# A hybrid encoder step on one core: the first query stack in places of its own, transposes on two PSUM banks ahead of the value product, the output projection drained by halves

## The chip, the cores and the metric

The kernel runs on one core of a Trainium2 chip. The metric is the device time of one execution in microseconds (us); less is better. The engines are TensorE (PE in the profile; PEld is its weight loads), VectorE (DVE), ScalarE (ACT), GpSimd (POOL) and the sync engine SP, which issues the DMAs. Each runs its own instruction stream in order and waits on semaphores.

## The reference: what is computed

Two layers of an encoder trunk act on 1088 token rows (1024 of a prompt, 64 of a sample) of width 1024. In each layer:

```
xn  = rmsnorm(x)                      # then one input projection, 14 units of 256 columns
y_a = conv + gated linear recurrence  # width 512
y_b = attention over the 256 keys per row that an indexer picks (top-k), 4 heads
y_c = attention with two softmax maps per head, p0 - lam * p1, 4 heads, rmsnorm per head
x   = x + rmsnorm_post([y_a, y_b, y_c] @ w_out)
```

The prompt rows see the prompt's own keys up to their block; the sample rows see 1024 cached keys and their own 64. Keys, values and the recurrence's states are outputs too.

## The kernel before, in words

**Rows** are worked in nine tiles of up to 128 (`ORDER = [2, SAMPLE, 3, 0, 1, 4, 5, 6, 7]`; tile 8 is the sample). A prompt tile t sees 128(t+1) keys, the sample 1088.

**First part of a layer** (the list `FRONT`): TensorE transposes the normalized rows, multiplies by the weight units (`L1376` channels first, `L1443` token rows first for the last four units bv, bg, cv, cg) and computes the indexer's scores. Weight units come through a ring of two buffers; SP's `load_unit(u)` (L572) waits until unit u-2 is used up. VectorE finds each row's top-k threshold by a bitwise search over the scores (`count`, L1211), then writes a mask for each tile (L1277 to L1280, `sel_ready`). The keys of ck and bk go out through two staging buffers: ScalarE copies (L928), GpSimd computes the part that rounding lost (`klo_st`, L752), SP stores and crosses halves (`keys_out`, L600 and L604).

**Between the parts**: GpSimd lays out the queries of the first tile, rounded (`qc_hi`, L790) and the rest (`qc_lo`, L795) for kind C (`pad_c`), and the same for kind B (`pad_b`, L821, L826); SP crosses halves of them by small DMAs (`cross_c` L654, `cross_b` L664). In the kernel before `qc` lies on top of the scores' region `r_sc` and the masks' region `r_ix`, so GpSimd first waits for `sel_ready` of all seven scored tiles (before L762). In SP's stream these crossings stand behind the loads of the caches (L619, L620), the stores of states (L622, L624) and the stores of values (L627, L629).

**Attention** (the list `STEPS`, made by `schedule()`; every engine walks the same list): 72 units, one per tile, kind and head. For unit i:

- `("qk", i, m)`: score products into one of two PSUM slots (L1506 sample, L1510 prompt, L1513/L1516 masks); VectorE takes row maxima (L1297), ScalarE exponentials (L1045); VectorE joins the two maps (L531 to L538, `comb_ready`).
- `("tr", i, g)`: TensorE transposes up to four 128-key blocks into the one bank `tbank` (L1530); ScalarE (kind C) or VectorE (kind B) copies them out (`evac_pT`, L515, L517). A tile has one group g for t up to 3, two for t = 4 to 7, three for the sample.
- `("pv", i)`: the value product from `pT` into `obank` (L1547); VectorE divides (`divide`, L552, L556).
- `("ytr", n)` after a tile's last head: transposes of the gated output through the same `tbank` (L1557), copied out by ScalarE (L1059).
- `("proj", n, q)`: a quarter of the output projection of tile n (L1579), placed as filler in later units; two banks `mixb`. After the fourth quarter `("square", n)`: ScalarE squares and sums both banks (L1070), GpSimd makes the row scale (L865, L867). `("rows", n)`: VectorE scales from PSUM by `rso` and `gpost` into `res` (L1318), GpSimd adds `xres` (L874), SP stores y (L644) and loads the next `xres` (L638).

The order inside a unit, for a tile with several groups, is: next unit's scores, a projection quarter where there is one, the first transpose group, the value product of the unit in front, the other groups. With one group the value product comes first:

```
        if len(groups) == 1:
            steps += pv
        ...
        steps += nxt[1:] + fill + groups[:1]
        ...
        if len(groups) > 1:
            steps += pv
        steps += groups[1:]
```

Each transpose group waits for the copy of the group before it (`pe.wait_ge(t_drained, n)`), since there is one bank. The weights `w_out` are loaded over the sample's caches after the sample's last value product.

Of the kernel before, what the change touches and what calls it, by code (L numbers as in the profile page):

```python
# [6 lines left out]
P = 128  # L7
DM = 1024
# [14 lines left out]
CHALF = 32  # L23
# [62 lines left out]
def schedule():  # L86
# [43 lines left out]
    while waiting:  # L130
        f = some_proj()
        steps += f + ([("rows", f[-1][1])] if len(f) > 1 else [])
    steps.append(("ytr", NT - 1))
    waiting += [(NT - 1, q) for q in range(4)]
    while waiting:
        f = some_proj()
        steps += f + ([("rows", f[-1][1])] if len(f) > 1 else [])
# [66 lines left out]
TJOB = {k: n for n, k in enumerate([s for s in STEPS if s[0] in ("tr", "ytr")])}  # L204
# [6 lines left out]
def build(nc, x0, w_in, acst, gate_w, npost, w_out, ckT, kidxT, vcache,  # L211
# [7 lines left out]
    with ctx:  # L219
# [13 lines left out]
        def sb(name, cols, dt=f32):  # L233
# [14 lines left out]
        gpost, at_gpost = region("gpost", DM)  # L248
        xres = sb("xres", DM)
# [48 lines left out]
        kraw_st = [xres[:, b * STAGE:(b + 1) * STAGE] for b in range(2)]  # L298
        klo_st = [rounded("klo%d" % b, STAGE, at_gpost + 4 * b * STAGE) for b in range(2)]
# [14 lines left out]
        mixsq2 = mixsq.rearrange("p (s b) -> p s b", s=2)  # L314
        wg = r_res[:, :].rearrange("p (j g n) -> p j g n", j=AJ, g=2)
        res = r_res
        res2, gpost2 = (a[:, :].rearrange("p (s b) -> p s b", s=2) for a in (r_res, gpost))
# [14 lines left out]
        sso, rso = sm[:, 176:178], sm[:, 178:180]  # L332
# [28 lines left out]
        t_filled, t_drained = sem("t_filled"), sem("t_drained")  # L361
# [29 lines left out]
        yT_ready = sem("yT_ready")  # L391
        sso_ready, rso_ready, res_ready = sem("sso_ready"), sem("rso_ready"), sem("res_ready")
# [110 lines left out]

        def evac_pT(eng, copy, i, g):
# [3 lines left out]
            eng.wait_ge(t_filled, TJOB[("tr", i, g)] + 1)  # L508
# [3 lines left out]
            src = tbank.rearrange("p (c n) -> p c n", c=4)  # L512
# [5 lines left out]
            ins.then_inc(t_drained, 1)  # L518
# [21 lines left out]
        def divide(dve, i, link):  # L540
# [5 lines left out]
            if n >= 2 and kind == "C" and h == 0:  # L546
                dve.wait_ge(t_filled, TJOB[("ytr", n - 2)] + 1)
# [11 lines left out]
        for layer in range(DEPTH):  # L559
            x_from = y if layer else x0  # L560
            with nc.Block() as block:  # L561

                @block.sync
                def _(sp):
# [42 lines left out]

                    for u in range(3, len(UNITS)):
# [1064 lines left out]
```

## Time and profile before

| | us |
|---|---|
| median of 3 runs | 1873.43 (1867.35 to 1875.39) |
| the profiled execution | 1874.46 |
| its span, first to last instruction | 1872.7 |
| TensorE busy in the span | 1677.5 (90%) |
| VectorE busy | 1211.1 (65%) |
| ScalarE busy | 569.0 (30%) |
| GpSimd busy | 424.3 (23%) |

Mean granted TensorE clock 0.945 of full speed (1 is 2.4 GHz, 0.5 is 1.2 GHz). A row of a timeline gives the start in us from the span's start, the busy time in us, the engine, the line of the kernel, the operation with out<-in, the number of instructions merged, and in brackets the idle time of the engine just before with what ended it. The first layer's attention runs from about 510 to 894 us, the second's from about 1442 to 1830.

### The profile page before, as it was taken

To read this page: it belongs to the slowest core of one execution; us is meant where nothing else is said; L and a number is where in the kernel's file an instruction comes from. 1 tells how busy PE (TensorE), PEld (TensorE's weight loads), DVE (VectorE), ACT (ScalarE), POOL (GpSimd) and SP (SyncE) were. 2 spreads that over 40 slices of the span, in tenths; PEclk is the share of its full clock that TensorE was granted. 3 is DMA by queue.
4 is the path that set the end of the run, shared out by engine and by line. 5 is a ranking of instruction groups with operands and counts; after the bars stand their busy time and mean duration, and the time that the engine had idled before them with its cause. 6 is when DMAs were issued, how large, how long until landed. Compare 5 with 4: busy or idle time off the path is not lost. (4 is left out here: it accounts for less than half of the span.)

```text
span 1872.7 us, 21079 instructions
## 1 busy us (share of the span) xinstructions
PE 1677.5 (90%) x7330; PEld 1123.5 (60%) x7330; DVE 1211.1 (65%) x2510; ACT 569.0 (30%) x1111; POOL 424.3 (23%) x535
## 2 busy tenths in 40 slices
PE   6999999999487989999769999999994878899997
PEld 4566666688345456666345666667883554566663
DVE  3379999999265345665033799999992553456650
ACT  2276421200133133333022854112001331234330
POOL 2002423300113343221110033242001133432211
PEclk8999999999789989999879999999997799899998
DMA  4100011300402112110051000113004020121100
GB/s 160 48 23 23 23 46 51 113 23 34 160 1 102 30 33 62 34 35 23 34 160 49 23 23 23 45 60 104 23 34 160 1 103 29 33 62 35 34 23 34
DMA packets 39176, 99.18 MB, mean 53 GB/s; under 512 B 8672, under 2 KB 27616, under 8 KB 34720
## 3 DMA queue, kind: packets, MB, share of 16 engines
q1 hardware_dynamic: 39072, 97.85, 15.9%
q8 instruction: 59, 0.97, 0.2%
q14 instruction: 45, 0.37, 0.1%
HBM read 66.84 MB, written 18.14 MB: 45 GB/s over the span
## 5 line engine op out<-in xcount | busy, mean ns | idle before, releaser
L1376 PE MATMUL ps<-r_xn,r_w 128*128 128x384 f32 (+1 forms) x1824 | 591.0, 477 | 14.8 <-DVE r_xn L1110 11.8
L1376 PEld LDWEIGHTS ps<-r_xn,r_w 128*128 128x128 f32 x1824 | 347.8, 193 | 211.8 <-issue 25.7
L1211 DVE TENSOR_SCALAR_CACHE_REDUCE r_ix<-r_sc,smi 128x384 bf16<-128x384 f32 x434 | 405.3, 998 | 2.1
L1297 DVE TENSOR_REDUCE sm<-ps 128x1 f32<-128x384 f32 (+8 forms) x216 | 171.7, 810 | 207.4 <-PE ps L1516 129.6
L1045 ACT ACTIVATE r_sc<-ps,sm 128x384 f32<-128x384 f32 (+8 forms) x216 | 169.7, 787 | 341.0 <-DVE sm L1297 340.7
L1443 PE MATMUL ps<-r_w,r_xn 128*128 128x256 f32 (+1 forms) x1152 | 251.3, 380 | 0.0
L1443 PEld LDWEIGHTS ps<-r_w,r_xn 128*128 128x128 f32 (+1 forms) x1152 | 210.9, 184 | 40.1 <-issue 5.0
L1547 PE MATMUL ps<-r_vg,r_w 128*128 128x64 f32 (+1 forms) x1184 | 161.5, 282 | 26.7 <-DVE r_w L552 15.2
L1547 PEld LDWEIGHTS ps<-r_vg,r_w 128*128 128x128 f32 (+1 forms) x1184 | 150.0, 199 | 36.5 <-DVE r_w L515 21.6
L1530 PE MATMUL ps<-ident,r_sc 128*128 128x128 f32 (+1 forms) x720 | 121.4, 279 | 39.9 <-ACT r_w L515 17.0
L1579 PE MATMUL ps<-r_xn,r_ag 128*128 128x512 f32 (+1 forms) x288 | 146.9, 658 | 9.6 <-DVE r_res L1318 6.1
L1530 PEld LDWEIGHTS ps<-ident,r_sc 128*128 128x128 f32 (+1 forms) x720 | 85.3, 150 | 82.7 <-issue 32.6
L1579 PE MATMUL ps<-r_xn,r_vg 128*128 128x512 f32 (+1 forms) x288 | 130.7, 596 | 0.0
L1510 PE MATMUL ps<-kst_c,qc_hi 128*128 128x512 f32 (+3 forms) x192 | 82.1, 428 | 51.4 <-DMA qc_lo<-qc_lo 44.8
L552 DVE TENSOR_SCALAR r_w<-ps,sm 128x64 f32<-128x64 f32 (+1 forms) x144 | 40.0, 278 | 132.8 <-PE ps L1547 131.8
L1174 DVE SCALAR_TENSOR_TENSOR r_sc<-r_vg,sm,r_sc 128x384 f32<-128x384 f32 (+6 forms) x98 | 97.8, 998 | 30.6 <-ACT r_vg L976 25.0
L1579 PEld LDWEIGHTS ps<-r_xn,r_ag 128*128 128x128 f32 (+1 forms) x288 | 56.7, 207 | 74.4 <-issue 67.6
L976 ACT ACTIVATE r_vg<-ps 128x384 f32<-128x384 f32 (+6 forms) x112 | 88.5, 796 | 31.3 <-PE ps L1413 26.0
L1012 ACT ACTIVATE r_vg<-ps 128x512 f32<-128x512 f32 (+1 forms) x40 | 22.1, 553 | 227.0 <-PE ps L1443 227.0
L515 DVE COPY r_w<-ps 128x512 f32<-128x512 f32 (+3 forms) x112 | 59.6, 532 | 43.1 <-PE ps L1530 42.3
L1579 PEld LDWEIGHTS ps<-r_xn,r_vg 128*128 128x128 f32 (+1 forms) x288 | 51.3, 185 | 57.4 <-issue 57.1
L515 ACT COPY r_w<-ps 128x512 f32<-128x512 f32 (+3 forms) x112 | 51.6, 461 | 105.7 <-PE ps L1530 105.6
(188 smaller groups left out, 1971.0 us busy)
## 6 DMA issues: line engine op xcount, KB each, us to landing
r_w<-w_in SPq DMA_DIRECT2D x28, 1024.0 KB, 4.9
r_xn<-w_out SPq DMA_DIRECT2D x2, 4096.0 KB, 14.0
y<-r_res SPq DMA_DIRECT2D x16, 512.0 KB, 2.9
r_vg<-x SPq DMA_DIRECT2D x8, 512.0 KB, 9.8
r_xn<-ckT SPq DMA_DIRECT2D x2, 2048.0 KB, 8.1
r_xn<-vcache SPq DMA_DIRECT2D x2, 2048.0 KB, 13.8
o_v<-r_vg SPq DMA_DIRECT2D x4, 1024.0 KB, 10.5
xres<-x SPq DMA_DIRECT2D x8, 512.0 KB, 4.4
```

Source lines behind the costliest of these rows:

```text
L515: ins = copy(pT[i % 2][:, k0:k1, 0:r], src[:, 0:k1 - k0, 0:r])
L976: drains_x(nc.scalar.activation(dst, src, ACT.Relu, scale=scale), key)
L1045: ins = nc.scalar.activation(ex[2 * (i % 2) + m][0:r, 0:w], on_slot(s, w, r), ACT.Exp, bias=negm[0:r, c:c + 1], accum_out=den[0:r, c:c + 1])
L1174: ins = vec.scalar_tensor_tensor(sc[t][0:r, 0:w], src, iw[0:r, t, h:h + 1], sc[t][0:r, 0:w], ALU.mult, ALU.add)
L1211: ins = vec.tensor_scalar(unsel[t][0:rows(t), :], sc[t][0:rows(t), :], b, None, ALU.is_ge, ALU.add, accum_out=cnt[0:rows(t), c:c + 1])
L1297: vec.tensor_reduce(negm[0:r, c:c + 1], on_slot(s, w, r), X, ALU.max, negate=True)\
L1376: ins = nc.tensor.matmul(on_ring(key, cn), w[:, k, P * s + at:P * (s + 1) + at], xnT[:, k, c0:c0 + cn], start=(k == 0), stop=(k == KT - 1))
L1443: ins = nc.tensor.matmul(on_ring(key)[0:rows(t), BW * (t - t0):BW * (t - t0 + 1)], xnT[:, k, P * t:P * t + rows(t)], w[:, k, :], start=(k ...
L1510: ins = nc.tensor.matmul(out, q, kst[kind][:, h, c0:c0 + cn], start=(n2 == 0), stop=(n2 == 1 and not more))
L1530: ins = nc.tensor.transpose(tbank[0:kn, P * (k - 4 * g):P * (k - 4 * g) + r], ex[2 * (i % 2)][0:r, P * k:P * k + kn], ident[0:r, 0:r])
L1547: ins = nc.tensor.matmul(obank[0:r, :], pT[i % 2][0:kn, k, 0:r], vals, start=(k == 0), stop=(k == nk - 1))
L1579: ins = nc.tensor.matmul(mixb[0:r, part // 2, :], yk, wo[:, k, c0:c0 + BANK], start=(k == 0), stop=(k == KT - 1))
```

## The change

Four things are changed together.

1. **Query places.** Two new regions `r_q0`, `r_q1` hold `qc_hi` and `qc_lo`; the key staging buffers share them; `gpost` and `xres`, which were regions of their own, now lie in `r_ix` and `r_sc` behind what attention uses. GpSimd's `pad_c(0)` waits for the staging buffers' DMAs instead of `sel_ready`. SP issues `cross_c(0)` right after the last key piece, ahead of the weight loads of bg, cv and cg, and `cross_b(0)` ahead of the cache loads; `gpost` and the first `xres` are loaded after `sel_ready`.
2. **Transpose banks.** `tbank` becomes two banks, 6 and 3, used in turn. From the first sample score product to the sample's last transpose group only bank 6 is used, as bank 3 belongs to the sample's score slot.
3. **Order.** All groups of a unit go ahead of the value product of the unit in front; VectorE's `divide` moves behind the last group.
4. **Output projection.** `mixb` is one bank. After each half (two quarters) ScalarE copies it to `res` and squares it from there; GpSimd adds the two sums; VectorE scales `res` in place. ScalarE's copy of a tile's first half waits for the store of the tile before.

```diff
@@ schedule
-        return [("proj", n, q)] + ([("square", n)] if q == 3 else [])
+        return [("proj", n, q)] + ([("square", n, q // 2)] if q % 2 else [])
...
-        steps += nxt[1:] + fill + groups[:1]
-        if fill and fill[-1][0] == "square":
-            finish.append(fill[-1][1])
+        steps += nxt[1:] + fill + groups
+        finish += rows_of(fill)
         if len(groups) > 1:
             steps += pv
-        steps += groups[1:]
@@
+def transpose_banks():
+    samples = [i for i, (t, _, _) in enumerate(ATT) if t == SAMPLE]
+    start = STEPS.index(("qk", samples[0], 0))
+    end = max(n for n, s in enumerate(STEPS) if s[0] == "tr" and s[1] == samples[-1])
+    job, used, last = {}, [0, 0], 1
...
+        if s[0] in ("tr", "ytr"):
+            last = 0 if start <= n <= end else 1 - last
+            job[s] = (last, used[last])
+            used[last] += 1
...
@@ build
-              for b, at in (("hi", at_ix + 4 * (SCW // 2)), ("lo", at_sc + 16 * N))]
+              for b, at in (("hi", at_q0), ("lo", at_q1))]
...
+        gpost = r_ix[:, SCW // 2:SCW // 2 + DM]
+        xres = r_sc[:, 4 * N:4 * N + DM]
...
-        tbank = ps[:, 6 * BANK:7 * BANK]
+        tbank = [ps[:, b * BANK:(b + 1) * BANK] for b in (6, 3)]
...
-        mixb = ps[:, 2 * BANK:4 * BANK].rearrange("p (s b) -> p s b", s=2)
+        mixb = ps[:, 2 * BANK:3 * BANK]
@@ SP
                         if UNITS[u] == "bv":
                             keys_out("bk")
-                    for b in range(2):
-                        sp.wait_ge(klo_in[b], 16 * len(KPIECES))
-                    sp.dma_start(gpost[:, :], npost[layer]).then_inc(gpost_in, 16)
-
+                            cross_c(0)
+
+                    cross_b(0)
                     wait_ring_filled(sp, UNIT_END[UNITS[-1]])
                     sp.dma_start(kTc, ckT[layer]).then_inc(kc_in, 16)
...
-                    for b in range(2):
-                        sp.wait_ge(k_stored[b], 16 * (len(KPIECES) // 2))
-                    cross_c(0)
-                    cross_b(0)
+                    sp.wait_ge(sel_ready, len(SCORED))
+                    sp.dma_start(gpost, npost[layer]).then_inc(gpost_in, 16)
                     finish(0)
@@ GpSimd
-                    pool.wait_ge(sel_ready, len(SCORED))
+                    for b in range(2):
+                        pool.wait_ge(klo_in[b], 16 * len(KPIECES))
+                        pool.wait_ge(k_stored[b], 16 * (len(KPIECES) // 2))
                     for half in qc:
                         ins = nc.gpsimd.memset(half.bitcast(f32), 0.0)
...
-                            pool.wait_ge(sso_ready, n + 1)
+                            pool.wait_ge(sso_ready, 2 * n + 2)
+                            link(nc.gpsimd.tensor_tensor(rso[0:r, b:b + 1], sso[0:r, b, 0:1], sso[0:r, b, 1:2], ALU.add))
@@ ScalarE
-                            nc.scalar.activation(mixsq2[0:r, :, :], mixb[0:r, :, :], ACT.Square,
-                                                 accum_out=sso[0:r, n % 2:n % 2 + 1]).then_inc(sso_ready, 1)
+                            if n and half == 0:
+                                act.wait_ge(y_stored, 16 * n)
+                            part = res2[0:r, half, :]
+                            nc.scalar.activation(part, mixb[0:r, :], ACT.Copy).then_inc(mix_drained, 1)
...
+                            nc.scalar.activation(mixsq[0:r, 0:BANK], part, ACT.Square,
+                                                 accum_out=sso[0:r, n % 2, half:half + 1]).then_inc(sso_ready, 1)
@@ VectorE
-                            if g == 0 and i >= 1:
+                            if g == groups_of(i) - 1 and i >= 1:
                                 divide(dve, i - 1, link)
...
-                            vec.scalar_tensor_tensor(res2[0:r, :, :], mixb[0:r, :, :],
-                                                            rso[0:r, n % 2:n % 2 + 1], gpost2[0:r, :, :],
-                                                     ALU.mult, ALU.mult).then_inc(mix_drained, 1)
+                            vec.scalar_tensor_tensor(res[0:r, :], res[0:r, :], rso[0:r, n % 2:n % 2 + 1], gpost[0:r, :],
+                                                     ALU.mult, ALU.mult).then_inc(rows_done, 1)
@@ TensorE
+                                pe.wait_ge(t_drained[1], HELD)
...
-                            n = TJOB[s]
+                            b, n = TJOB[s]
                             if n:
-                                pe.wait_ge(t_drained, n)
+                                pe.wait_ge(t_drained[b], n)
...
-                            pe.wait_ge(t_drained, TJOB[("tr", i, groups_of(i) - 1)] + 1)
+                            for g in range(groups_of(i)):
+                                wait_t_drained(pe, ("tr", i, g))
...
+                            if part % 2 == 0 and n + part:
+                                pe.wait_ge(mix_drained, 2 * n + part // 2)
```

## Rows read from the trace of the kernel before

**Rows 1.** The page: busy us, share of the span and instructions of TensorE and its weight loads.

```profile
PE 1677.5 (90%) x7330; PEld 1123.5 (60%) x7330; DVE 1211.1 (65%) x2510; ACT 569.0 (30%) x1111; POOL 424.3 (23%) x535
```

**Rows 2.** Stages: busy us (instructions) of PE, PEld, DVE, ACT, POOL; clock; DMA share; GB/s.

```profile
500.00:525.00 25.00, 11.59 (x48) 8.16 (x48) 8.32 (x27) 7.27 (x20) 1.12 (x4) 0.58 0.42 134
```

**Rows 3.** Timeline of TensorE: last token rows and first scores, layer 1; first scores, layer 2.

```profile
379.76 107.95 PE L1443 MATMUL ps<-r_w,r_xn 128*128 128x256 f32 x494
510.23 0.66 PE L1510 MATMUL ps<-kst_c,qc_hi 128*128 128x384 f32 x1 [22.51 <-DMA qc_lo<-qc_lo]
...
1442.48 0.66 PE L1510 MATMUL ps<-kst_c,qc_hi 128*128 128x384 f32 x1 [22.30 <-DMA qc_lo<-qc_lo]
```

**Rows 4.** Timeline of SP's DMA issues, 366 to 512 us.

```profile
366.68 58.55 SPq L572 DMA_DIRECT2D r_w<-w_in  x3
...
487.75 0.33 SPq L619 DMA_DIRECT2D r_xn<-ckT  x1
...
502.50 3.80 SPq L654 DMA_DIRECT2D qc_hi<-qc_hi  x4
506.35 2.50 SPq L654 DMA_DIRECT2D qc_lo<-qc_lo  x4
```

**Rows 5.** Timeline of GpSimd, the first tile's queries, layer 1.

```profile
477.74 0.95 POOL L762 MEMSET qc_hi<- 128x1024 f32 x1 [112.23 <-DVE r_ix L1280]
...
481.49 3.11 POOL L795 TENSOR_TENSOR qc_lo<-r_qk,qc_hi 32x256 fp32r<-32x256 f32 x4
488.29 0.85 POOL L821 CAST qb_hi<-r_qk 64x256 fp32r<-64x256 f32 x2 [3.68 <-ACT r_vg L1012]
```

**Rows 6.** GpSimd by line and shape, 340 to 490 us: count, busy us, mean ns, idle before.

```profile
L752 POOL TENSOR_TENSOR klo<-xres,kst_b 64x384 fp32r<-64x384 f32 x8 | 8.0, 996 | 13.3 <-issue 9.6 <-ACT kst_b L934 3.4
...
L795 POOL TENSOR_TENSOR qc_lo<-r_qk,qc_hi 32x256 fp32r<-32x256 f32 x4 | 2.9, 720 | 0.3
```

**Rows 7.** Timeline of ScalarE: the last piece of unit bv leaves PSUM, layer 1.

```profile
393.49 0.38 ACT L1012 ACTIVATE r_vg<-ps 64x256 f32<-64x256 f32 x1 [3.00 <-PE ps L1443]
```

**Rows 8.** DMA issues, 480 to 530 us: count, KB each, median us to landing.

```profile
r_xn<-vcache SPq DMA_DIRECT2D x1, 2048.0 KB, 13.8
```

**Rows 9.** Timeline of TensorE: first sample scores; sample units of kind C and B, layer 1.

```profile
533.14 1.93 PE L1506 MATMUL ps<-r_xn,r_res 128*64 128x512 f32 x4
...
546.60 0.46 PE L1530 MATMUL ps<-ident,r_sc 64*128 64x64 f32 x4 [2.61 <-ACT r_w L515]
...
561.48 1.15 PE L1547 MATMUL ps<-r_xn,r_w 128*64 128x64 f32 x16
...
564.07 0.46 PE L1530 MATMUL ps<-ident,r_sc 64*128 64x64 f32 x4 [1.20 <-ACT r_w L515]
565.00 0.24 PE L1530 MATMUL ps<-ident,r_sc 64*64 64x64 f32 x1 [0.46 <-ACT r_w L515]
...
584.81 0.24 PE L1530 MATMUL ps<-ident,r_sc 64*64 64x64 f32 x1 [0.59 <-DVE r_w L515]
```

**Rows 10.** Stages, columns of rows 2: first sample units, tile 4, the sample stage.

```profile
545.00:555.00 10.00, 7.92 (x39) 3.79 (x39) 4.58 (x8) 3.76 (x9) 0.72 (x1) 0.83 0.01 2
735.00:745.00 10.00, 8.98 (x48) 8.04 (x47) 5.81 (x15) 1.77 (x4) 6.44 (x10) 0.66 0.37 118
541.00:595.00 54.00, 43.30 (x281) 24.89 (x280) 28.59 (x60) 17.87 (x37) 11.68 (x18) 0.94 0.04 11
```

**Rows 11.** TensorE by line, 698 to 895 us (tiles 4 to 7, layer 1), columns of rows 6.

```profile
L1530 PE MATMUL ps<-ident,r_sc 128*128 128x128 f32 x212 | 36.0, 284 | 9.5 <-DVE r_w L515 4.4 <-DVE sm L531 4.4 <-ACT r_w L515 0.5
...
L1557 PE MATMUL ps<-ident,r_w 128*128 128x128 f32 x16 | 2.6, 286 | 2.1 <-ACT r_w L515 2.1
```

**Rows 12.** Timelines of ScalarE and TensorE: the layer's end, square, copy, last projection.

```profile
907.49 1.02 ACT L1070 ACTIVATE r_w<-ps 128x1024 bf16<-128x1024 f32 x1 [20.61 <-PE ps L1579]
...
908.50 0.59 ACT L1059 ACTIVATE r_vg<-ps 128x512 f32<-128x512 f32 x1
...
910.94 6.68 PE L1579 MATMUL ps<-r_xn,r_ag 128*128 128x512 f32 x8 [3.06 <-DVE r_res L1318]
```

More of the change, by code:

```diff
@@ L101, in some_proj, with rows_of @@
         n, q = waiting.pop(0)
-        return [("proj", n, q)] + ([("square", n)] if q == 3 else [])
+        return [("proj", n, q)] + ([("square", n, q // 2)] if q % 2 else [])
+    def rows_of(f):
+        return [f[-1][1]] if f and f[-1][0] == "square" and f[-1][2] else []
     steps += qk(0)
@@ L131, in schedule @@
         f = some_proj()
-        steps += f + ([("rows", f[-1][1])] if len(f) > 1 else [])
+        steps += f + [("rows", n) for n in rows_of(f)]
     steps.append(("ytr", NT - 1))
@@ L136, in schedule @@
         f = some_proj()
-        steps += f + ([("rows", f[-1][1])] if len(f) > 1 else [])
+        steps += f + [("rows", n) for n in rows_of(f)]
     return units, steps
@@ L203 @@
 UNIT_END["ik"] = ("fm", "ik", 0, 2)
-TJOB = {k: n for n, k in enumerate([s for s in STEPS if s[0] in ("tr", "ytr")])}
+def transpose_banks():
[3 more added lines that the diff above has]
+    job, used, last = {}, [0, 0], 1
+    held = 0
+    for n, s in enumerate(STEPS):
+        if s[0] in ("tr", "ytr"):
+            last = 0 if start <= n <= end else 1 - last
+            job[s] = (last, used[last])
+            used[last] += 1
+        if n == start:
+            held = used[1]
+    return job, held
+TJOB, HELD = transpose_banks()
 def groups_of(i):
@@ L247, in build @@
         r_res, at_res = region("r_res", DM)
-        gpost, at_gpost = region("gpost", DM)
-        xres = sb("xres", DM)
+        r_q0, at_q0 = region("r_q0", DM)
+        r_q1, at_q1 = region("r_q1", DM)
         cst = sb("cst", C_N)
@@ L313, in build @@
         mixsq = r_w[:, :].bitcast(bf16)[:, 2 * (2 * NT * P + 1024 + DC):2 * (2 * NT * P + 1024 + DC) + DM]
-        mixsq2 = mixsq.rearrange("p (s b) -> p s b", s=2)
         wg = r_res[:, :].rearrange("p (j g n) -> p j g n", j=AJ, g=2)
         res = r_res
-        res2, gpost2 = (a[:, :].rearrange("p (s b) -> p s b", s=2) for a in (r_res, gpost))
+        res2 = r_res[:, :].rearrange("p (s b) -> p s b", s=2)
         ssx, rsx = sm[:, 0:NT], sm[:, 16:16 + NT]
@@ L606, in keys_out, with cross_c, cross_b @@
                                              klo_st[b][DB * g:DB * (g + 1), 0:cn].bitcast(f32)).then_inc(klo_in[b], 16)
+                    def cross_c(n):
+                        r = rows(ORDER[n])
+                        for half, ready in zip(qc, (qc_hi, qc_lo)):
+                            sp.wait_ge(ready, 4 * STACKED.index(n) + 4)
+                            for g in range(2):
+                                for m in range(2):
+                                    p0, p1 = DB * g + CHALF * m, DB * (1 - g) + CHALF * m
+                                    sp.dma_start(half[p1:p1 + CHALF, g, m, :, 0:r].bitcast(f32),
+                                                 half[p0:p0 + CHALF, g, m, :, 0:r].bitcast(f32))\
+                                      .then_inc(qc_in, 16)
+                    def cross_b(n):
+                        r = rows(ORDER[n])
+                        for half, ready in zip(qb, (qb_hi, qb_lo)):
+                            sp.wait_ge(ready, 2 * STACKED.index(n) + 2)
+                            for g in range(2):
+                                sp.dma_start(half[DB * (1 - g):DB * (2 - g), g, :, 0:r].bitcast(f32),
+                                             half[DB * g:DB * (g + 1), g, :, 0:r].bitcast(f32)).then_inc(qb_in, 16)
                     for u in range(3, len(UNITS)):
@@ L859, in _ @@
                                                         ALU.mult).then_inc(y_ready, 1)
-                        elif s[0] == "square":
+                        elif s[0] == "square" and s[2]:
                             n = s[1]
```

94 lines of the change are left out of this document (43 added, 51 removed).

## The prediction

> **What bounds the kernel now.** I read the page first: TensorE is busy 90% of the span, no other engine above 65% [rows 1]. So whatever shortens a stretch must remove idle time of TensorE or time that it spends at the slow clock, and I read next where its idle time lies: in the table by stage, then in its timeline.
>
> Three places count. The **largest** is between the token rows and the first attention scores: TensorE ends the token rows at 379.76 + 107.95 = 487.71 us and starts the scores at 510.23, after 22.51 us that end with a DMA of `qc_lo`; in the second layer it is 22.30 [rows 3]. The data is not what is late. GpSimd was let go by VectorE's last mask at 477.7 and had `qc_lo` ready at 481.49 + 3.11 = 484.6 [rows 5]; SP is late: from 487.75 it issues the cache loads and the stores of states and values, and reaches the crossing of `qc_hi` only at 502.50, that of `qc_lo` at 506.35 [rows 4]. The scores start 1.38 us after the last issue. The idle engine then starts slow: the stretch from 500 to 525 has a granted clock of 0.58 [rows 2].
>
> The **second** is tiles 4 to 7, with two transpose groups per unit: in the first layer TensorE is idle 9.5 us ahead of L1530 and 2.1 ahead of L1557 [rows 11], mostly for a copy of the one transpose bank or for a reciprocal of VectorE that stands behind such a copy. The **third** is the sample, with three groups on one bank: in a unit of kind C it waits 1.20 us for the copy of the first group and 0.46 for that of the second, although the value product (561.48 to 564.07 - 1.20 = 562.87) stands between the first two; in kind B only 0.59 is left, ahead of the third group [rows 9].
>
> **The change part by part.** The sum is made against the profiled execution, 1874.46 us (span 1872.7 and 1.8 around it), which lies 1.0 above the median of the runs.
>
> *Query places, the start.* `pad_c(0)` and `cross_c(0)` move ahead of three weight loads. On GpSimd two memsets and four casts took 481.49 - 477.74 = 3.75 us and the subtractions 3.11 [rows 5]; SP's eight DMAs 3.80 and 2.50 [rows 4]. The last key crossings are issued just ahead of 366.68 [rows 4]; with 1.4 us to land, 6.9 on GpSimd and 2.5 on SP (the `qc_hi` issues lie beside the subtractions) SP comes to the load of bg near 377.5 instead of 366.68. TensorE needs bg when bv is done, at 393.1: its last piece is copied out at 393.49 [rows 7]. Even at the 13.8 us of a cache of twice its size [rows 8] it lands at 391.3. Nothing is exposed; the cover is bv's token rows, and without them this step would cost its 11 us. cv and cg wait for used-up ring buffers anyway.
>
> Then `qc_in` is met long before 487.7, and TensorE's first score waits only for the last token rows to be copied out; GpSimd's wait for the same ends at 488.29 [rows 5]. So the scores start near 488.3: 510.23 - 488.3 = 21.9 us, and 22.30 - 0.6 = 21.7 in the second layer. ScalarE's exponentials still wait for all masks, but these are done at 477.7. **-43.6 us.** TensorE also comes in at full clock. The dip of rows 2 costs at most 25 x 0.42 = 10.5 us a layer, nearly all inside the idle time already counted, and the first units wait for a chain of VectorE and ScalarE anyway; between 0 and -4 a layer I take -1: **-2.**
>
> What is late next: `qb` and the caches. `pad_b(0)` still starts at 488.29; it has half the instructions of `pad_c(0)`, so below 4 us, and its four issues are below the 3.80 + 2.50 of eight. SP therefore gets to the caches between 492 and 496 instead of 487.75, and they land 14.2 us later (0.4 for the issue in front), at 506 to 510. The first sample scores came 533.14 - 510.23 = 22.9 us after the first scores [rows 9, 3], so they want them at 511.2. Nothing, with 1 to 5 us to spare. The loads of `gpost` and `xres` now stand behind the value stores but are first used when the first projection is done, after the sample stage and so behind 595 [rows 10]: nothing; without that cover, below 13.8 us each [rows 8].
>
> *Order and banks, the sample.* Here only one bank is used, and the value product no longer stands between the groups. The copy of the first group ends when ScalarE (VectorE for kind B) has finished the next unit's exponentials or maxima, whatever TensorE does. So TensorE waits through the time that the value product filled, and the value product, 562.87 - 561.48 = 1.39 us, comes on top behind the third group. Eight units: 8 x 1.39 = 11.1 us a layer; the first carries a shorter product, which I neglect. **+22.2 us.** Were the product hidden again, 0.
>
> The longer gaps also touch the clock. A gap of 2.61 us came before a granted clock of 0.83 over 10 us [rows 9, 10], a loss of 1.7; gaps of 1.20 + 0.46 in a unit mostly left it alone, as the mean of 0.94 over the stage shows. With the change each unit of kind C has 1.20 + 1.39 + 0.46 = 3.05 us of gaps, kind B 1.98. From 0 to 8 x 1.7 = 13.6 a layer I take 2.5, half of the three further C units: **+5.**
>
> *Order and banks, tiles 4 to 7.* Two groups on two banks wait for no copy between them, and the value product behind them covers both copies. VectorE reaches its reciprocal earlier, since the copies don't wait for the second group. Idle 9.5 + 2.1 = 11.6 a layer goes [rows 11]: **-23.2**, between 0 (the wait returns at L1547) and this; I take the full end because the second bank is free for a whole unit. The clock fell once a layer in these tiles, 10 us at 0.66 after such gaps [rows 10], a loss of 3.4; I take 2 of it: **-4.** One-group tiles keep their order.
>
> *Projection by halves.* ScalarE's 1.02 becomes two copies of 128x512 at 0.59 [rows 12] and two squares of half size, some 1.5 us more a tile, in-order ahead of its transposes' copies. In tiles 4 to 7 the second bank covers that; in one-group tiles the value product waits for such a copy. From 0 to 18 x 1.5 = 27 I take **+4**. GpSimd gets one small addition per tile, on no path but the last. At a layer's end TensorE waited 3.06 us for square, row scale and VectorE's product [rows 12]; now for one copy, one square and the copy of L1557, about 1.8, and the second half of the last tile waits for a store that is issued while the first half runs. I take 2 a layer: **-4.**
>
> Sum: -43.6 - 2 + 22.2 + 5 - 23.2 - 4 + 4 - 4 = -45.6, so 1874.46 - 45.6 = **1829 us**.
>
> **The rivals.** *Sample at the slow clock (slower).* The gaps drop the clock to 1.2 GHz through the whole sample stage. It has 43.3 us of busy TensorE in 54 at a clock of 0.94 [rows 10]; at 0.5 that is 43.3 x 0.88 = 38 more a layer, 76 for the 5 that I counted: 1900. It decides the sign from a mean clock of about 0.6 there. For it: the dip of 0.83. Against: it came back to full speed within that window, with gaps at every unit. Chance 0.04. The Trainium skill, "TensorE: Matmul & The Clock Gate", Part 1, says that the slow rate is the default state and that activity releases it, so the page speaks against longer gaps; it does not say that this stage falls for good.
>
> *Caches late.* If the queries of kind B take SP to 500, the sample waits up to 6 us a layer: 1841. For it: the margin of 1 to 5. Chance 0.12.
>
> *Tiles 4 to 7 gain nothing.* ScalarE's longer stint or VectorE's later `divide` turns the waits into waits at L1547: 1829 + 27 + 4 = 1860. Chance 0.12.
>
> *The early queries don't start attention early*, because some other wait holds the first scores until SP is through: 1829 + 44 = 1873. I find no such wait. Chance 0.04.
>
> *GpSimd is held up beside VectorE.* Its ten instructions now run while VectorE counts. In rows, the key subtractions beside the counts took 996 ns for 384 columns, 2.6 ns each, and `qc_lo` without them 720 for 256, 2.8 [rows 6]: no slowing. Were all twice as long, bg would land up to 5 us late a layer: 1839. Chance 0.04. [...]
>
> **How the numbers follow.** The forecast has 0.64. The low end takes the start's whole clock gain (-6 more), no clock loss in the sample (-5) and half of its product hidden (-12): 1806. The high end takes the sample's full clock loss (13.6 x 2 - 5 = 22): 1851, with late caches 1855. From 1806 to 1855 lie the forecast, late caches and the held-up GpSimd: 0.80. A measurement of this kernel can tell about 0.5% from no change, 9.4 us. Below 1864 lie all but the slow sample, the start that stays and a part of the third rival: faster 0.91, same 0.05, slower 0.04.
>
> **What would show it.** In the changed profile the first L1510 row starts near 488 with no DMA as releaser, its pair in the second layer near 22 us earlier relative to the token rows; the sample's groups stand one behind the other with gaps of 2.6 and 0.5 us; L1530's idle time in tiles 4 to 7 falls below 2 us, and no new idle time at L1547 takes its place; L1506's first row has no wait for ckT or vcache. Wrong would be a mean clock below 0.8 in the sample stage, or L1547 waiting for L515 in tiles 4 to 7.

## The result and the profile after

The changed kernel takes **1855.67 us** (median of 14 runs, 1848.93 to 1863.77) against 1872.09 for the kernel before beside it: a ratio of 0.9916, interval 0.9899 to 0.9933. It is faster, by 16 us and not by the 43 forecast, and lies just above the range. Its profiled execution took 1851.8 us (span 1850.0), so profile against profile the change brought 22.7 us.

The table gives TensorE's stages in us, layer 1 / layer 2, each worked out as the difference of two start or end times in TensorE's timeline. "Sample" runs from the first sample score to the last third transpose group, "one-group tiles" from the first projection to the first score of tile 4, "tiles 4 to 7" to the last value product.

| stage | before | after | sum of both layers | forecast |
|---|---|---|---|---|
| token rows' end to first score | 22.51 / 22.30 | 0.72 / 0.73 | -43.4 | -43.6 |
| first score to first sample score | 22.91 / 25.10 | 23.52 / 23.52 | -1.0 | -2 |
| sample | 61.60 / 62.60 | 79.94 / 73.21 | +28.9 | +27.2 with the next |
| to the first projection | 15.90 / 16.76 | 18.63 / 19.32 | +5.3 | in the row above |
| one-group tiles | 87.67 / 87.08 | 93.06 / 92.89 | +11.2 | +4 |
| tiles 4 to 7 | 195.35 / 195.10 | 187.46 / 187.47 | -15.5 | -27.2 |
| last projections | 34.27 / 34.16 | 31.89 / 31.87 | -4.7 | -4 |

With some 4 us less in the stretches up to the token rows this adds to the difference of the two profiles. The start came to the microsecond; the loss is in the other rows.

The busy line of the page after, which answers to [rows 1]: TensorE is as busy as before, in a shorter span. ScalarE has 22 us and 72 instructions more, the projection halves.

```profile
PE 1683.9 (91%) x7330; PEld 1131.7 (61%) x7330; DVE 1207.0 (65%) x2510; ACT 590.8 (32%) x1183; POOL 427.0 (23%) x553
```

TensorE's timeline at the first scores of both layers, against [rows 3]; the bracket is the idle time ahead and what ended it. No DMA releases them any more.

```profile
487.41 0.41 PE L1548 MATMUL ps<-kst_c,qc_hi 128*128 128x384 f32 x1 [0.72 <-issue]
...
1411.91 0.41 PE L1548 MATMUL ps<-kst_c,qc_hi 128*128 128x384 f32 x1 [0.73 <-issue]
```

SP's issues, against [rows 4]: the crossings are issued some 111 us before the scores want them, and the caches leave at 490.9 and 491.5, 3 us later than before. TensorE's row of the first sample score, behind them here, has no wait.

```profile
374.21 2.41 SPq L654 DMA_DIRECT2D qc_lo<-qc_lo  x4
376.66 0.58 SPq L610 DMA_DIRECT2D r_w<-w_in  x1
...
490.88 0.58 SPq L677 DMA_DIRECT2D r_xn<-ckT  x1
491.51 0.45 SPq L678 DMA_DIRECT2D r_xn<-vcache  x1
...
510.93 1.07 PE L1544 MATMUL ps<-r_xn,r_res 128*64 128x512 f32 x2
```

TensorE's timeline in the sample, against [rows 9]: a unit of kind C, one of kind B, and the first projection. The gaps are 2.53 + 0.46 and 1.32 + 0.52 us, near the 3.05 and 1.98 forecast. The last row is an unforeseen one: the output weights are late by 2.32 us (3.03 in layer 2), where the kernel before waited 1.29 and 2.17.

```profile
546.08 0.46 PE L1568 MATMUL ps<-ident,r_sc 64*128 64x64 f32 x4 [2.53 <-ACT r_w L553]
547.00 0.31 PE L1568 MATMUL ps<-ident,r_sc 64*64 64x64 f32 x1 [0.46 <-ACT r_w L553]
...
566.78 0.46 PE L1568 MATMUL ps<-ident,r_sc 64*128 64x64 f32 x4 [1.32 <-DVE r_w L553]
567.76 0.31 PE L1568 MATMUL ps<-ident,r_sc 64*64 64x64 f32 x1 [0.52 <-DVE r_w L553]
...
609.50 2.90 PE L1620 MATMUL ps<-r_xn,r_ag 128*128 128x512 f32 x3 [2.32 <-DMA r_xn<-w_out]
```

TensorE by line from 698 to 907 us (tiles 4 to 7 and the first of the last projections), against [rows 11]: busy us and mean ns of one, then the idle time ahead and its releasers. The transposes no longer wait for a copy of their bank. They still wait 7.4 us for VectorE's reciprocal (`sm`, L569), where they waited 4.4 for it before: part of the waiting for copies has become waiting for the reciprocal. In all TensorE is idle for 8.3 us in these tiles of a layer, where it was idle for 13.3, and busy for 179.1 us, where it was busy for 181.9.

```profile
L1586 PE MATMUL ps<-r_vg,r_w 128*128 128x64 f32 x432 | 53.8, 275 | 2.5 <-DVE r_w L590 2.5
...
L1568 PE MATMUL ps<-ident,r_sc 128*128 128x128 f32 x214 | 30.1, 278 | 7.4 <-DVE sm L569 7.4
```

What makes that reciprocal late is seen in the timelines of VectorE, GpSimd and TensorE around 737 us. First VectorE:

```profile
735.22 1.28 DVE L1356 SCALAR_TENSOR_TENSOR r_res<-r_res,sm,r_ix 128x1024 f32<-128x1024 f32 x1
...
737.52 1.48 DVE L594 SCALAR_TENSOR_TENSOR r_w<-r_w 128x64 f32<-128x64 f32 x1
...
738.93 0.15 DVE L569 RECIPROCAL sm<-sm 128x1 f32<-128x1 f32 x1
```

GpSimd:

```profile
736.57 2.34 POOL L912 TENSOR_TENSOR r_res<-r_res,r_sc 128x1024 f32<-128x1024 f32 x1 [2.10 <-DVE r_res L1356]
```

TensorE:

```profile
739.23 0.74 PE L1568 MATMUL ps<-ident,r_sc 128*128 128x128 f32 x5 [2.17 <-DVE sm L569]
```

L594 squares a 128x64 block, with both operands in SBUF, and takes 0.22 to 0.23 us elsewhere in these tiles; here it takes 1.48 and ends at 739.00, 0.09 behind the residual addition of GpSimd (736.57 + 2.34 = 738.91). It is held once in each of the four tiles, for 1.48, 1.34, 1.23 and 1.10 us in the first layer, and ends 0.08 to 0.09 us behind the addition each time. The kernel before had the same pair (VectorE 1.70 us, ending at 735.94; GpSimd ending at 735.86), and I had not looked for it:

```profile
734.24 1.70 DVE L556 SCALAR_TENSOR_TENSOR r_w<-r_w 128x64 f32<-128x64 f32 x1
```

```profile
733.50 2.36 POOL L874 TENSOR_TENSOR r_res<-r_res,xres 128x1024 f32<-128x1024 f32 x1 [2.96 <-DVE r_res L1318]
```

It is not this square alone. In the one-group tiles of the kernel before, VectorE's join of the two maps, which also has two operands in SBUF, started during an addition and took 2.09 us, where its median at this shape is 0.35:

```profile
640.08 2.09 DVE L538 SCALAR_TENSOR_TENSOR r_sc<-r_sc,sm 128x128 f32<-128x128 f32 x1
```

```profile
639.68 2.35 POOL L874 TENSOR_TENSOR r_res<-r_res,xres 128x1024 f32<-128x1024 f32 x1
```

In the one-group tiles TensorE's value product waits up to 1.17 us because ScalarE copies a projection half (L1104) and squares it (L1110) before it copies the transposes (L553). ScalarE after:

```profile
684.04 0.60 ACT L1104 ACTIVATE r_res<-ps 128x512 f32<-128x512 f32 x1 [2.46 <-PE ps L1620]
684.67 0.63 ACT L1110 ACTIVATE r_w<-r_res 128x512 bf16<-128x512 f32 x1
685.21 0.19 ACT L1110 ACTIVATION_READ_ACCUMULATOR r_w<-r_res 128x1 f32 x1
685.30 0.35 ACT L553 COPY r_w<-ps 128x256 f32<-128x256 f32 x1
```

TensorE after, the product it holds up, and the waits of the layer's end that answer to the 3.06 us of [rows 12]:

```profile
685.71 0.66 PE L1586 MATMUL ps<-r_vg,r_w 128*128 128x64 f32 x4 [1.17 <-ACT r_w L553]
...
906.78 3.67 PE L1620 MATMUL ps<-r_xn,r_ag 128*128 128x512 f32 x8 [1.58 <-ACT r_vg L1096]
...
914.77 2.41 PE L1620 MATMUL ps<-r_xn,r_ag 128*128 128x512 f32 x5 [0.89 <-ACT r_res L1104]
```

### The profile page after: what moved, and what is told of

Same layout as the page of the kernel before. It is cut to its first block and busy times, and to the rows that moved or that the text cites. A ratio compares the mean times of both kernels' runs of the same rounds, so it can differ in the third digit from the quotient of the medians.

```text
span 1850.0 us, 21195 instructions
## 1 busy us (share of the span) xinstructions
PE 1683.9 (91%) x7330; PEld 1131.7 (61%) x7330; DVE 1207.0 (65%) x2510; ACT 590.8 (32%) x1183; POOL 427.0 (23%) x553
## 5 line engine op out<-in xcount | busy, mean ns | idle before, releaser
L1568 PE MATMUL ps<-ident,r_sc 128*128 128x128 f32 (+1 forms) x720 | 109.1, 276 | 55.6 <-ACT r_w L553 25.7
L1620 PE MATMUL ps<-r_xn,r_ag 128*128 128x512 f32 (+1 forms) x288 | 144.4, 648 | 11.6 <-DMA r_xn<-w_out 5.4
L1214 DVE SCALAR_TENSOR_TENSOR r_sc<-r_vg,sm,r_sc 128x384 f32<-128x384 f32 (+6 forms) x98 | 97.8, 998 | 28.9 <-ACT r_vg L1014 23.4
L553 DVE COPY r_w<-ps 128x512 f32<-128x512 f32 (+3 forms) x112 | 56.8, 531 | 42.2 <-PE ps L1568 42.0
L1356 DVE SCALAR_TENSOR_TENSOR r_res<-r_res,sm,r_ix 128x1024 f32<-128x1024 f32 (+1 forms) x18 | 23.3, 1292 | 74.3 <-POOL sm L905 74.3
## 6 DMA issues: line engine op xcount, KB each, us to landing
o_v<-r_vg SPq DMA_DIRECT2D x4, 1024.0 KB, 11.2
```

The lines of the kernel that those rows point to most:

```text
L553: ins = copy(pT[i % 2][:, k0:k1, 0:r], src[:, 0:k1 - k0, 0:r])
L1214: ins = vec.scalar_tensor_tensor(sc[t][0:r, 0:w], src, iw[0:r, t, h:h + 1], sc[t][0:r, 0:w], ALU.mult, ALU.add)
L1568: ins = nc.tensor.transpose(tbank[b][0:kn, P * (k - 4 * g):P * (k - 4 * g) + r], ex[2 * (i % 2)][0:r, P * k:P * k + kn], ident[0:r, 0:r])
L1620: ins = nc.tensor.matmul(mixb[0:r, :], yk, wo[:, k, c0:c0 + BANK], start=(k == 0), stop=(k == KT - 1))
```

## The experiments

Each time is the median beside runs of the kernel before on the same chip; a ratio is to that kernel, with its 95% interval. Stages are those of the table above, layer 1 / layer 2, from one profiled execution. Where an experiment moves the value product, VectorE's division moves with it.

**The parts alone.** Old order in the sample only, on the changed kernel:

```diff
-        steps += nxt[1:] + fill + groups
+        old = len(groups) == 3
+        steps += nxt[1:] + fill + (groups[:1] if old else groups)
...
             steps += pv
+        if old:
+            steps += groups[1:]
...
```

> The changed kernel with the old order in the sample's units alone (first group, value product, other groups). Theory A, the order cost the sample: its stage, from the first sample score to the third group of its last unit, took 79.7 and 73.0 us in the two layers against 61.4 and 62.4 before, and goes back to 61 to 63; with the weights w_out waited for as before the kernel gains 28 to 34 us on the changed one, to about 1824. Theory B, the stage is slow because attention starts beside the value stores and in another state of the clock: the stage stays above 70 us, and the time within 5 us of 1856.

Measured: 1821.44 us, 0.9711 (0.9694 to 0.9728); sample 62.44 / 62.46. The new order costs 34 us, in the sample and the stretch behind it, and this kernel beats both.

Early query places alone, on the kernel before:

```diff
                         if UNITS[u] == "bv":
                             keys_out("bk")
+                            cross_c(0)
...
-                    cross_c(0)
-                    cross_b(0)
...
```

> The kernel before with the query places alone (regions, crossings, weight loads and caches as in the change; old order, one bank, projection undivided). Theory A: the start's gain is whole, 22.5 and 22.3 us of waiting shrink to below 1 each and nothing gives them back: 43 us below the kernel before, 1826 to 1832. Theory B: the sample's stage grows from 62 to above 70 us: 1845 or more.

Measured: 1827.88 us, 0.9753 (0.9734 to 0.9771); start 0.73 / 0.72. All that the change brings at the start, and more than the whole change brings.

Projection by halves alone, on the kernel before:

```diff
-        return [("proj", n, q)] + ([("square", n)] if q == 3 else [])
+        return [("proj", n, q)] + ([("square", n, q // 2)] if q % 2 else [])
...
+                            nc.scalar.activation(part, mixb[0:r, :], ACT.Copy).then_inc(mix_drained, 1)
...
```

> The kernel before with the projection by halves alone. Theory A, ScalarE's longer stint delays the transposes' copies in the one-group tiles: from the first projection to the first score of tile 4 takes 92 to 93 us instead of 87.4, the layer's end 2.4 us less: 6 us slower than before, about 1878. Rival, the second bank or the order costs those 5.5 us: the stretch stays at 87 to 88 and the kernel is 3 to 5 us faster, about 1868.

Measured: 1888.29 us over a wide spread (1877.3 to 1898.0, the profiled execution at its low end), 1.0064 (1.0038 to 1.0089), 10 us above what I expected; one-group tiles 92.74 / 92.94 where the kernel before had 87.67 / 87.08. The +11.2 of that stage is the halves' and not the order's. Where the executions above 1886 us spend their further time no trace shows; their mean granted clock is 0.94 where the profiled one has 0.95.

Two banks with the old order in all units:

```diff
-        steps += nxt[1:] + fill + groups
+        steps += nxt[1:] + fill + groups[:1]
...
             steps += pv
+        steps += groups[1:]
...
```

> The changed kernel with the old order in all units (two banks, early queries and halves kept). If the second bank alone frees tiles 4 to 7, their stage (first score of tile 4 to the last value product) takes 185 to 187 us as in the changed kernel (193 before), and the time equals that of the run with the old order in the sample alone, about 1824. If the order is what frees them, the stage takes 190 or more and the time is 8 to 15 us above that run.

Measured: 1826.22 us, 0.9739 (0.9723 to 0.9755); tiles 4 to 7 192.09 / 192.10. Against 195.2 before and 187.5 after, the order gives 4.6 of the 7.7 us of a layer: it belongs in these tiles and not in the sample. The other 3.1 are not the second bank's alone, since `e3_halves`, with one bank, had 194.16 / 194.18, which is 1 us of them. The time is 5 us above that of `e1_sample_old`, not the 8 to 15 expected. With two banks in the old order the transposes' waits for a copy are gone, and their wait for the reciprocal has risen from 4.4 us a layer to the first figure of this row of TensorE's waits in tiles 4 to 7:

```profile
PE ps L1571 <- DVE sm L572: 9.5, 5, 2.4
```

**Is VectorE held up by GpSimd's addition?** On the kernel of the first run:

```diff
-                            nc.gpsimd.tensor_tensor(res[0:r, :], res[0:r, :], xres[0:r, :], ALU.add)\
+                            nc.gpsimd.tensor_tensor(res[0:r, 0:8], res[0:r, 0:8], xres[0:r, 0:8], ALU.add)\
```

> The kernel of e1_sample_old with GpSimd's addition of the residual cut from 1024 columns to 8 (the other columns of the residual are left out; nothing else changes). In tiles 4 to 7 of the changed kernel VectorE's 128x64 two-input instruction took 1.48 us instead of 0.23 while GpSimd's addition of 2.34 us ran, and TensorE's wait behind it was 2.17 us. Theory (VectorE is held up by the addition): the 1.48 us instruction goes back to some 0.23, the 2.17 us wait to 0.9 or less, once for each of the four tiles stored in this stage: tiles 4 to 7 from 189.1 and 187.5 us to 183 to 185, the time from 1821 to some 1811 to 1814. Rival (the 1.28 us product over the row alone makes VectorE late): the wait stays at 1.5 us or more, the stage within 1 us, the time at 1818 to 1823.

Measured: 1806.14 us, 0.9636 (0.9615 to 0.9656); tiles 4 to 7 181.61 / 181.66, a little more than expected. The group of VectorE's squares (L597 in both; ns min/median/max) from 720 to 912 us, in the kernel of the first run and then in this one:

```profile
L597 DVE SCALAR_TENSOR_TENSOR r_w<-r_w x12: 224/225/1349, 739.0 to 853.7; 128x64 f32<-128x64 f32 x12
```

```profile
L597 DVE SCALAR_TENSOR_TENSOR r_w<-r_w x13: 224/225/228, 720.8 to 854.2; 128x64 f32<-128x64 f32 x13
```

The product over the row (1.28 us) is still there; TensorE's wait for the reciprocal in these tiles of the first layer is 3.1 us, where it was 7.4. So the addition caused more than half of that wait. This kernel leaves out most of the residual, so it shows the cause and is no kernel to use.

**The same with nothing left out.** On the changed kernel itself, the row product, and with it the addition, one unit later. The square of the last kind C head is then over, and kind B has no such square.

```diff
-        if finish:
+        if finish and units[i - 1][1] == "B":
             steps.append(("rows", finish.pop(0)))
```

> The changed kernel itself with that one move of the product and the addition, and nothing else. Theory: the missing part of the gain in tiles 4 to 7 comes back there, 187.5 us to 181 to 183.5 in each layer, the time from 1855.7 to 1843 to 1849. Rival as in e9_rows_later: the stage stays above 186 us, the time at 1852 to 1858.

Measured: 1833.39 us, 0.9788 (0.9762 to 0.9814), below what I expected; tiles 4 to 7 181.34 / 181.35. TensorE's transposes by line, 698 to 907 us, to be read against the 7.4 us above:

```profile
L1568 PE MATMUL ps<-ident,r_sc 128*128 128x128 f32 x208 | 28.1, 273 | 2.8 <-DVE sm L569 2.7
```

The wait for the reciprocal is 2.7 us a layer, not gone. GpSimd's addition is as long as ever, and VectorE works beside it. This kernel's GpSimd, then its VectorE:

```profile
730.36 2.38 POOL L912 TENSOR_TENSOR r_res<-r_res,r_sc 128x1024 f32<-128x1024 f32 x1
```

```profile
730.33 0.89 DVE L553 COPY r_w<-ps 128x512 f32<-128x512 f32 x2
731.50 0.28 DVE L590 TENSOR_SCALAR r_w<-ps,sm 128x64 f32<-128x64 f32 x1 [0.29 <-PE ps L1586]
```

The copies and the division, which read PSUM, run while the addition runs and take what they take elsewhere in these tiles (0.89 for two copies, 0.28). So the rival, a hold of whatever VectorE runs, falls. Of the 20.4 us between this span (1829.6) and the changed kernel's, 12.2 are tiles 4 to 7, 2.6 the one-group tiles, and 6.7 the first layer's sample, which is the clock (below).

**ScalarE's stint.** On the kernel of the first run, copy and square behind the copy of the transposes:

```diff
-        steps += nxt[1:] + fill + (groups[:1] if old else groups)
+        steps += nxt[1:] + fill[:1] + (groups[:1] if old else groups) + fill[1:]
```

> The kernel of e1_sample_old with ScalarE's copy and square of a finished projection half moved behind the unit's copy of the transposes. Theory (the stage of tiles 3, 0 and 1 grew because ScalarE copies the transposes only after 1.4 us of copy and square): the waits of 1.08 and 1.17 us before value products go, the stage falls from 91.5 and 92.9 us to 86 to 89, the time from 1821 to 1810 to 1815. Rival (what was behind is then ahead: ScalarE's exponentials of the next unit come 1.4 us later, and the transposes behind them wait instead): the stage within 1.5 us, the time at 1818 to 1824. A second rival, that half banks cost TensorE itself time: the waits go but the stage falls by under 2 us.

Measured: 1819.90 us, 0.9702 (0.9678 to 0.9725); one-group tiles 90.37 / 90.03, where the first run had 91.45 / 92.95. TensorE's waits from 653 to 720 us (line waited for: us in total, times, longest), in the first run's kernel and then in this one:

```profile
PE ps L1589 <- ACT r_w L556: 2.5, 3, 1.2
...
PE ps L1589 <- DVE r_w L593: 2.0, 2, 1.7
```

```profile
PE ps L1589 <- DVE r_w L593: 3.7, 2, 3.3
...
PE ps L1589 <- ACT r_w L556: 0.3, 2, 0.2
```

Over the whole stage in the first layer the wait for ScalarE falls from 4.7 to 0.3 us, as the theory has it, and the wait for VectorE's division of the unit in front rises from 7.9 to 11.0: neither forecast holds whole.

**The output weights.** On the kernel of the first run, loaded in two halves:

```diff
+                            if s[1] == last + 1:
+                                wait_filled(sp, ("qk", last, 0))
+                                sp.dma_start(wo[:, 0:KT // 2, :], w_out[layer][:, 0:KT // 2, :]).then_inc(wo_in, 16)
...
-                            sp.dma_start(wo, w_out[layer]).then_inc(wo_in, 16)
+                            sp.dma_start(wo[:, KT // 2:KT, :], w_out[layer][:, KT // 2:KT, :]).then_inc(wo_in, 16)
...
```

> The kernel of e1_sample_old with the output weights loaded as two halves: the first, which lies where the cached keys were, as soon as the sample's last score product has ended, the second, where the cached values were, after its last value product as now. Theory (the wait of 2 to 3 us before the first projection is the whole transfer's time from the sample's last value product): it falls below 0.5 us, the stretch up to the first projection from 14.9 and 16.4 us to 13 to 14, the time from 1821 to 1815 to 1818. Rival (the second half still ends as late, because it starts as late and shares the queue): the second quarter of the projection waits in place of the first, and the time stays at 1819 to 1823.

Measured: 1814.17 us, 0.9678 (0.9651 to 0.9706); to the first projection 13.34 / 13.34, and no wait for `w_out` is left.

**Why the sample lost more than its value products.** The value product between the second and third group:

```diff
-        steps += nxt[1:] + fill + groups
+        steps += nxt[1:] + fill + (groups[:2] if old else groups)
...
             steps += pv
+        if old:
+            steps += groups[2:]
...
```

> The changed kernel with the sample's value product between its second and third transpose group, instead of behind the third (changed kernel) or behind the first (kernel before). Theory (the loss is one uncovered copy of a transpose group for each group that stands without a product in front of it, and the slower clock follows from the idle time): about half of the loss, the stage of the sample at 69 to 73 us in each layer (62.5 in the old order, 79.9 and 73.2 in the new), the time at 1832 to 1842. Rival (the granted clock falls only where three groups stand together): 63 to 66 us in each layer, the time at 1822 to 1828. Second rival (any two groups together let the clock fall as far as three): 73 to 80 us, 1845 to 1855.

Measured: 1845.06 us, 0.9830 (0.9794 to 0.9866); sample 76.35 / 76.32. The stage is the second rival's, but in the one execution that was profiled, 1852.87 us; the four lie between 1838.1 and that, and the median stands at the edge between the theory and this rival. So between these two the run doesn't decide; the first rival is out. Two views tell what the stage is made of. TensorE's waits in the sample (first layer; in the first run's kernel the second, which has the same three figures), in the order first run (old order), this one (middle), changed kernel:

```profile
PE ps L1571 <- ACT r_w L556: 8.1, 8, 2.6
PE ps L1571 <- DVE r_w L556: 2.3, 4, 0.6
```

```profile
PE ps L1571 <- ACT r_w L556: 11.0, 4, 3.4
PE ps L1571 <- DVE r_w L556: 4.5, 4, 1.3
```

```profile
PE ps L1568 <- ACT r_w L553: 12.9, 8, 3.4
PE ps L1568 <- DVE r_w L553: 6.8, 8, 1.3
```

They are 10.4, 15.5 and 19.7 us: half of the further waiting in the middle order, as the theory says. And TensorE's windows over the same stage (length, busy us and matmuls, granted clock, DMA share, GB/s), in the same order, the changed kernel with both its layers:

```profile
1414.40:1476.90 62.50, 51.58 (x309) 0.92 0.06 18
```

```profile
513.40:589.80 76.40, 60.38 (x309) 0.79 0.03 8
```

```profile
510.90:590.90 80.00, 60.10 (x291) 0.79 0.05 14
...
1435.40:1508.60 73.20, 53.24 (x290) 0.88 0.05 15
```

The middle order has TensorE busy 8.8 us longer with the same 309 matmuls, at a mean granted clock of 0.79 in both layers: in this execution half of the waiting is gone and hardly any of the clock's loss. The changed kernel, at the same waits in both layers, has 0.79 in one and 0.88 in the other (and 0.88 in both when its rows come later), 6.9 us of busy time apart. The old order is not at one clock either: with gaps of 2.6 us in the first unit and 1.2 at most behind it, its traces have 0.85 to 0.95, and the stage takes 61.6 to 66.9 us at the same waits. Its two ends are the first layer of the kernel before and the second of `e4_order_old`:

```profile
533.10:594.80 61.70, 50.79 (x309) 0.94 0.04 9
```

```profile
1419.90:1486.80 66.90, 55.92 (x309) 0.85 0.05 16
```

So the orders with more waiting have the lower clocks, 0.79 and 0.88, on the whole, but the same waits come with clocks up to 0.1 apart, and what decides was not found.

**The parts put together.** Old order in the sample, split weights, later rows:

```diff
-        if finish:
+        if finish and units[i - 1][1] == "B":
...
+                                sp.dma_start(wo[:, 0:KT // 2, :], w_out[layer][:, 0:KT // 2, :]).then_inc(wo_in, 16)
...
```

> The kernel of e7_wout_split with the product over a stored row and the addition behind it moved one unit later, so that GpSimd's addition no longer runs beside the last 128x64 two-input instruction of VectorE in the tile. Nothing is left out. Theory (VectorE is held only in an instruction that reads two operands from SBUF while the addition runs): that instruction is back at 0.23 us, tiles 4 to 7 fall from 189.1 and 190.3 us to 181.5 to 184, the time from 1814 to 1800 to 1805. Rival (the addition holds up whatever VectorE runs): the hold moves with the addition, the stage stays above 187 us and the time at 1811 to 1817.

Measured: 1794.39 us, 0.9576 (0.9549 to 0.9602), below the 1800 to 1805 expected; tiles 4 to 7 181.32 / 181.31. With ScalarE's later stint as well:

```diff
-        steps += nxt[1:] + fill + (groups[:1] if old else groups)
+        steps += nxt[1:] + fill[:1] + (groups[:1] if old else groups) + fill[1:]
```

> The kernel of e9_rows_later with ScalarE's copy and square behind the transposes' copy as well. Theory: the two stages are separate, so its gain of about 1.5 us a layer adds: 1797 to 1803. Rival (with the row product later, the square that releases it may be later too at no price, or the product over the row meets the divisions that TensorE already waited for in e6_square_late): no gain, 1800 to 1806.

Measured: **1788.74 us**, 0.9535 (0.9503 to 0.9568), the best of all and below what I expected; one-group tiles 85.63 / 86.10 after 88.36 / 88.29. By the medians the later square gains 5.7 us here and 1.5 by itself; by this stage, both layers together, it is 4.9 and 4.0, so the 1.5 understates it.

## Why the prediction was wrong, step by step

*Start, -43.6.* Right, by its steps: -43.4, and `e2_queries` shows it alone. SP came to bg's load at 376.66 (forecast 377.5), to the caches at 490.9 (forecast 492 to 496); nothing waited for either.

*Sample, +22.2 and +5 for the clock.* The mechanism was right, the sizes short. From the first sample score to the first projection the loss is 34.2 us. Its parts in the records: further waits for bank copies 19.7 - 10.4 = 9.3 a layer (forecast 11.1); TensorE busy 8.5 and 1.7 us longer than the 51.6 of `e1_sample_old` (50.7 to 55.9 in the other traces of the old order), with a value product of 18 matmuls and 1.4 us behind the window's end instead of in it, so that the clock took 9.9 and 3.1, 13 for my 5; and 1.0 and 0.9 more of waiting for the output weights, a wait that was in the trace of before and that I did not price. My bound of 13.6 us a layer for the clock held; the half of the C units that I took did not. One of my own signs of being wrong, a mean clock below 0.8 in the sample, came true in the first layer (0.79). In that layer the granted clock fell to 0.5 and came back to 1 six times, in the second four times; two of TensorE's windows in the first show one such swing:

```profile
523.50:529.50 6.00, 4.64 (x14) 0.50 0.00 0
530.00:536.50 6.50, 3.51 (x20) 1.00 0.00 0
```

The Trainium skill, "TensorE: Matmul & The Clock Gate", "A second HAM failure mode: psum-queue depth-cycling", tells of a bf16 kernel in which short idle times between groups of matmuls, its PSUM banks taken in turn, were enough to make the clock swing. This trace agrees in the swing and the short idle times, a mean of 0.79 with gaps of 0.5 to 3.4 us; it differs in that these transposes are f32 and use one bank.

*Tiles 4 to 7, -23.2 and -4.* **The step that failed most**, by 11.7 us. "VectorE reaches its reciprocal earlier, since the copies don't wait for the second group" is not what decided: 4.4 of the 9.5 us in [rows 11] already stood against the reciprocal and not against a copy, and a second bank cannot take these away. Behind the row product VectorE's square waited out GpSimd's addition, and the wait for the reciprocal grew to 7.4 us: of the 11.6 us of waiting a layer that I let go, 4.2 went. Moving the addition gave 181.35 us a layer, which is 27.8 less than before over both layers, where I had forecast 27.2. That this fits is in part luck: idle time falls by 9.9 us a layer there, not by 11.6, and busy time by 4, where I had 2 for the clock. The Trainium skill, "SBUF — State Buffer", "Who interferes with whom", says that a VectorE instruction with two SBUF inputs contends with a GpSimd instruction that reads SBUF, the later one waiting for the whole of the other. The trace agrees: 1.48 for 0.23 us beside the addition, and no hold of the instructions that read PSUM. I had weighed a hold between the two engines only for GpSimd's early queries, where VectorE's counts read one SBUF tensor and the queries' last subtractions took 3.12 us beside them, 3.11 without.

*Projection halves, +4.* Mis-sized: 11.2, inside my bounds of 0 to 27. I let the banks cover tiles 4 to 7, which they do, but in the one-group tiles two halves a tile each stand ahead of a copy that TensorE waits for, 1.08 to 1.17 us a time, and waits for VectorE's divisions stand beside them (7.6 us in the first layer, 6.9 before); `e3_halves` has the same loss without the rest of the change. In the changed kernel the waits are less than half of it. TensorE's windows over this stage, first layer, before and after, have 2.4 us more of idle time and 2.9 more of busy time with the same 307 matmuls, at a lower granted clock (the second layer alike); that the longer waits bring the lower clock is likely and not shown:

```profile
610.60:698.30 87.70, 77.56 (x307) 0.91 0.11 32
```

```profile
609.50:702.50 93.00, 80.49 (x307) 0.87 0.11 30
```

*Layer end, -4.* Right: -4.7, with 1.58 us of waiting for the copy and 0.89 for the half.

*Rivals and range.* Late caches, an early start that doesn't come and a held-up GpSimd did not happen. Tiles 4 to 7 gained a little over half, so that rival was half true by a mechanism that I had not named: the hold of VectorE. The range ended at 1855 and missed by less than 1 us, because its high end took in the sample's full clock loss and late caches, and no part of what the tiles and the halves could lose, though the text bounds both. It also added 4 us for late caches, which the text prices at 12; with 12 the range would have held the time, by a loss that did not come.

## To carry to other kernels

A wait that the trace already puts down to another engine than the one you relieve is not part of the gain: split the idle time of a line by releaser, and ask of each whether the change moves it. Look for one instruction whose longest is many times its median, and lay the other engines' timelines beside it; a hold like that was cured here by moving one of the two to another unit. An order that hides a copy with two banks exposes it with one, so choose it by the number of groups and banks.

## What the runs showed of the hardware

VectorE's 128x64 square of two SBUF operands took 1.10 to 1.72 us instead of 0.23 when it met GpSimd's 2.34 us addition, and ended less than 0.1 us behind it; a 128x128 join of two SBUF operands took 2.09 instead of 0.35. Copies and divisions that read PSUM beside the same addition took their usual time. One move of the addition by a unit was worth 6.1 us a layer in four tiles.

The same stage with the same waits ran at a granted clock of 0.79 in one layer and 0.88 in the next, 6.9 us apart. In the one trace of the middle order, with half of the further waiting, it was 0.79 in both; in the old order, with the least waiting, it was 0.85 to 0.95 at equal waits. What decides within an order stays open.
